# First inversion product on 128x128 block diagonals, with GpSimd-written level masks

## The edit

The mask tiles LM become 128x128 per block instead of 128x64. A new tile LVL holds the five level masks as block diagonals (zeros off the diagonal); VectorE fills it at the start of the stage with a memset and two copies. GpSimd reads each matrix twice (broadcast) and multiplies by LVL, so it writes 128x1024 elements where it wrote 128x512. inverse_left is one 128x128 matmul a block instead of two 64x64. The score products of a beat follow inverse_left instead of being interleaved with it.

```diff
-        LM = [[at(f"LM{x}{n}", 64 + 4 * x + 2 * n, [CB, HC]) for n in range(2)] for x in range(2)]
+        LM = [[at(f"LM{x}{n}", 64 + 20 * x + 4 * n, [CB, P]) for n in range(2)] for x in range(2)]
+        LVL = at("LVL", 204, [LEVELS, P])
...
+            dve.memset(LVL[:], 0.0).then_inc(dr.sem, dr.step("zero levels"))
             dve.memset(SM[0][:], 0.0).then_inc(dr.sem, dr.step("m0"))
+            dve.wait_ge(dr.sem, dr.at("zero levels"))
+            for h in range(2):
+                masks = sqs[head(h), SQ_AT["lvl01"] * P:SQ_AT["lvl01"] * P + LEVELS * HC]
+                dve.tensor_copy(LVL[head(h), :, tok(h)], masks.rearrange("p (a b) -> p a b", a=LEVELS)).then_inc(dr.sem, dr.step("levels"))
...
-                for h in range(2):
-                    hs = head(h)
-                    mm = pe.matmul(PB[x][hs, tok(cb)], LM[x][(LEVELS * g + lv) % 2][hs, cb, :], GBZ[(2 * g + x) % 6][hs, cb, HC:P], start=True, stop=True)
+                mm = pe.matmul(PB[x][:, tok(cb)], LM[x][(LEVELS * g + lv) % 2][:, cb, :], GBZ[(2 * g + x) % 6][:, cb, HC:P], start=True, stop=True)
...
                 for n in range(CB):
                     if q:
                         inverse_left(*q, n)
-                    if m and n % 2 == 0:
-                        score_wide(*m, masked_bank(beat), n // 2)
+                for n in range(CB // 2):
+                    if m:
+                        score_wide(*m, masked_bank(beat), n)
...
+                if at_level == x == 0:
+                    pool.wait_ge(STEP["dve_rec"].sem, STEP["dve_rec"].at("levels"))
...
-                pool.tensor_tensor(LM[x][at_level % 2][:], LL[j % 4][:], level(lv), ALU.mult).then_inc(pc.sem, pc.step(("lm", j, lv)))
+                pool.tensor_tensor(LM[x][at_level % 2][:].rearrange("p c (a b) -> p c a b", a=2), LL[j % 4][:].unsqueeze(2).to_broadcast([P, CB, 2, HC]),
+                                   twice(LVL[:, lv, :]).unsqueeze(1).to_broadcast([P, CB, 2, HC]), ALU.mult).then_inc(pc.sem, pc.step(("lm", j, lv)))
```

More of the change, by code:

```diff
@@ L533, in every @@
             return ap.unsqueeze(1).to_broadcast([P, CB, HC])
-        def level(lv):
-            return every(half_of(("lvl01", "lvl23", "lvl4id")[lv // 2], lv % 2))
         def pairs(ap):
```

## The computation

```python
def wkv7(r, w, k, v, a, b):
    # S_t = S_{t-1} diag(w_t) + (S_{t-1} a_t) b_t^T + v_t k_t^T ;  y_t = S_t r_t
    def step(S, inp):
        r_t, w_t, k_t, v_t, a_t, b_t = inp
        sa = jnp.einsum('bhvk,bhk->bhv', S, a_t)
        S = S * w_t[:, :, None, :] + sa[..., None] * b_t[:, :, None, :] + v_t[..., None] * k_t[:, :, None, :]
        y = jnp.einsum('bhvk,bhk->bhv', S, r_t)
        return S, y
```

## Baseline

| | |
|---|---|
| time, median of 3 runs | 2006.71 us (2004.17 to 2009.91) |
| time of the profiled execution | 2008.5 us |
| its span | 2006.6 us |
| TensorE busy | 1906.9 us (95%) |
| VectorE, ScalarE, GpSimd busy | 1139.9, 771.7, 221.6 us |
| instruction fetch queues q8 and q14, 225 to 380 us | 43 packets, 0.68 MB |
| L2294, first product, 1280 MATMUL records | 221.3 to 386.6 us |
| L2922, level mask on GpSimd, 40 of 128x512 | 1274 ns each, 28.6 us of waits for L2294 |

### Profiler output for the unedited kernel

The page is one execution under the profiler, slowest core; times in us unless marked ns, Lnnn a source line. Parts: engine busy times, 40 slices in busy tenths (PEclk is TensorE's granted clock), DMA queues, the critical chain, the costliest instruction groups (busy, mean ns, idle before and its releaser), DMA issues.

```text
span 2006.6 us, 34728 instructions
## 1 busy us (share of the span) xinstructions
PE 1906.9 (95%) x14308; PEld 1532.7 (76%) x14308; DVE 1139.9 (57%) x1749; ACT 771.7 (38%) x1255; POOL 221.6 (11%) x178
## 2 busy tenths in 40 slices
PE   7999966789999999998999999999999999999997
PEld 3877766667788787765778787877888788888885
DVE  6789755474444434567484746576554366566323
ACT  6777333334232212447532222235243244444211
POOL 1000344200201202014110202020000010000001
PEclk9999999999999999999999999999999989999999
DMA  5420000232332232220344454535520222322421
GB/s 196 139 84 32 3 4 4 84 131 95 93 96 92 77 114 79 98 69 33 126 147 159 148 180 143 208 126 169 156 77 32 74 84 90 110 94 84 152 89 42
DMA packets 61000, 201.44 MB, mean 100 GB/s; under 512 B 8000, under 2 KB 11200, under 8 KB 59584
## 3 DMA queue, kind: packets, MB, share of 16 engines
q1 hardware_dynamic: 60096, 192.93, 28.9%
q10 hardware_dynamic: 768, 6.55, 1.0%
HBM read 190.68 MB, written 6.42 MB: 98 GB/s over the span
## 4 chain that ended last, share of the span: by engine, by line
PE 70%; issue 19%; DVE 6%; POOL 2%; ACT 2%; DMA 0%; DVEq 0%; POOLq 0%; SPq 0%; ACTq 0%
PE bank L2097 17%; PE bank L2099 17%; PE bank L2098 17%; POOL HS L2958 2%; PE bank L2294 2%; PE bank L2302 1%; DVE HR L1682 1%; DVE wlo L1292 1%; PE bank L2265 1%; PE bank L2618 1%; PE bank L2604 1%; PE bank L2781 1%; DVE ADS L1668 1%; PE bank L2638 1%; PE bank L2104 1%
## 5 line engine op out<-in xcount | busy, mean ns | idle before, releaser
L1292 DVE TENSOR_TENSOR wlo<-raw,whi 128x1024 fp32r<-128x1024 f32 x270 | 327.4, 1223 | 568.9 <-ACT whi L741 567.7
L741 ACT ACTIVATE whi<-raw 128x1024 fp32r<-128x1024 f32 x270 | 282.2, 1057 | 708.5 <-PE bank L2099 691.9
L2097 PE MATMUL bank<-inh,whi 128*128 128x512 f32 x1200 | 470.8, 392 | 1.9 <-DVE inl L1559 1.6
L2099 PE MATMUL bank<-inh,wlo 128*128 128x512 f32 x1200 | 467.1, 389 | 0.0
L2098 PE MATMUL bank<-inl,whi 128*128 128x512 f32 x1200 | 467.0, 389 | 0.0
L2097 PEld LDWEIGHTS bank<-inh,whi 128*128 128x128 f32 x1200 | 225.3, 188 | 58.4 <-issue 6.6
L2099 PEld LDWEIGHTS bank<-inh,wlo 128*128 128x128 f32 x1200 | 225.2, 188 | 47.0
L2098 PEld LDWEIGHTS bank<-inl,whi 128*128 128x128 f32 x1200 | 225.3, 188 | 46.7 <-issue 0.7
L2097 PE MATMUL bank<-hidh,whi 128*128 128x512 f32 x576 | 228.6, 397 | 8.2 <-DVE HR L1682 5.4
L2099 PE MATMUL bank<-hidh,wlo 128*128 128x512 f32 x576 | 224.5, 390 | 0.0
L2098 PE MATMUL bank<-hidl,whi 128*128 128x512 f32 x576 | 224.3, 389 | 0.0
(11 more groups left out here) (423 smaller groups left out, 2818.4 us busy)
## 6 DMA issues: line engine op xcount, KB each, us to landing
raw<-in_mlp_w SPq DMA_DIRECT2D x128, 512.0 KB, 3.6
ADW<-in_w_ada SPq DMA_DIRECT2D x32, 768.0 KB, 5.0
raw<-in_w_up SPq DMA_DIRECT2D x44, 512.0 KB, 3.5
raw<-in_w_in SPq DMA_DIRECT2D x28, 512.0 KB, 3.6
raw<-in_a_w_rkv SPq DMA_DIRECT2D x24, 512.0 KB, 3.4
raw<-in_w_down SPq DMA_DIRECT2D x22, 512.0 KB, 3.4
raw<-in_a_wo SPq DMA_DIRECT2D x8, 512.0 KB, 7.7
raw<-in_b_wq SPq DMA_DIRECT2D x8, 512.0 KB, 3.3
```

The costliest lines, as they stand in the source:

```text
L741: act.activation(whi[u % SLOTS][:, :], raw[u % SLOTS][:, :], ACT.Copy).then_inc(w_hi, 1)
L1292: dve.tensor_tensor(lo[:, :], r[:, :], h[:, :].bitcast(F32), ALU.subtract).then_inc(w_lo, 1)
L2097: pe.matmul(o, w[:, wc], xh, start=start, stop=False)
L2099: return pe.matmul(o, r[:, wc], xh, start=False, stop=stop)
```

## Forecast, written ahead of the run

TensorE, working its queue in order, was taken to pace the inversion stage. About 2 us at the start, 16 in the first ten beats and +4.5, +4.5, +3.5 later sum to +31 us: 2037 us, range 2017 to 2055.

## Measured

Run time went up by 1.3%.

The changed kernel took 2031.85 us (median of 4 runs, 2030.36 to 2034.88) against 2006.66 us (median of 4 runs): ratio 1.0126, 95% interval 1.0107 to 1.0146, so 25 us slower.

The account below looks back on a forecast made before the run.

Parts of the forecast that it names:

- First ten beats: Beats 0 to 10 of the chunk-matrix inversion: 17 us more TensorE work, about 16 of it exposed.
- A beat without scores: Inversion beat with the first product alone: 0.85 us longer, plus two tile changes at 0.1 us each.
- Beats with scores: 28 of 40 inversion beats: from 0.98 to 2.66 us as scores no longer hide, plus two tile changes.
- The start: Start of the inversion: GpSimd's larger masks cost 2 us there; afterwards GpSimd keeps up.
- Two changes of tile shape a beat: TensorE switching between full-array and quadrant records in each inversion beat: an estimated 0.1 us each.
- The later beats: Three groups after the first ten beats: gaps swallow most added work, leaving +4.5, +4.5 and +3.5 us.
- the 31 us forecast: Sum over the inversion stage: start, first ten beats and later groups, +31 us, giving 2037 us.
- The step: Later groups of ten: 12 to 15 us work and 2 us switches added to 27.4, giving 44 against 40.
- the saved instructions an eighth: TensorE's issue gaps come with the number of instructions and would shrink by an eighth; part of the 1998 us case.
- The upper bound: Whole kernel at 2055 us if TensorE's gaps in the inversion can't absorb work.
- The strongest way to the other side: Inversion: full-array loads at quadrant speed, 0.06 us a record, gaps an eighth smaller: 1998 us; not slower 0.11 (faster 0.07, same 0.04).

## Review

### Why the prediction was right, and where a term was off

The prediction was 2037 us (range 2017 to 2055), slower with a chance of 0.89; measured were 2031.85 us, 25 us more than before. The main cause is the load of 128 columns per record of the first product, a full-array product (all 128 rows and columns of TensorE's array) where two products had used a quadrant each. The 16 full-array records take 1.93 us a beat, where both heads' 32 quadrant records, with the score products beside them in the other two quadrants, took 0.98 us. When the changed kernel loaded only 64 of the 128 columns, with the instructions otherwise the same in number, rows and moved columns, 16 records took 1.15 instead of 2.00 us and the kernel 2011.56 us: 20 of the 25 us went. The Trainium skill ("TensorE: Matmul & The Clock Gate", LDWEIGHTS) says that a weight load takes the number of columns over 1.2 in ns, an estimate of 107 for 128 and 53 for 64, and that rows don't matter; the runs come 8 and 9 ns above it, with 115 and 62 ns from record to record.

- First ten beats: +17 us of work, 16 of them exposed, was forecast; they went from 31.8 to 48.1 us, +16.3. That the two agree so closely is in part luck: 1.6 of the 16.3 us come from a fall of TensorE's granted clock in the first beat (6.54 us instead of 4.93), which was not forecast, and the array's own part is 14.7 us. A beat without scores went from 3.06 to 4.07 us, where the forecast made +1.05 (its own figures, 1.8 less 1.04 and two changes of shape, give +0.96). Beats with scores went to 4.56 or 4.93 us, +1.5 to +1.9 where +1.88 was forecast. The last 0.3 to 0.4 us of the scores run beside the second product; where narrow score products follow, they start only behind the scores, and the beat is the longer one. Set behind the quadrant products alone, with nothing else changed, the scores cost 3.5 us in these ten beats.
- The start: +2 us was forecast for the slower masks, and the first beat's copy came 2.0 us later, but that is luck too. The first product began 1.2 us later (behind a wait of 1.73 us for the first mask), and 0.8 us is its own greater length. With the new masks alone, and TensorE reading only their diagonal quadrants, the first product began 0.4 us later and the kernel took 2009.27 us (ratio 1.0016, 1.0003 to 1.0029), so GpSimd is not the cause.
- Two changes of tile shape a beat at 0.1 us each: alternating full-array and score products gave 0.12 us each at full clock. The Trainium skill ("TensorEngine Tiling (Array Packing)", Key Properties) says that changing the tiling mode drains TensorE; the 0.12 us at each change fit that.
- The later beats are the term that was mis-sized: +4.5, +4.5 and +3.5 us, 12.5 in all, were forecast, and +0.3, -0.3 and +2.5 us were measured. One execution scatters here: with the new masks alone, TensorE's instructions unchanged, these 29 beats took 127.4 us instead of 132.6, and against that the changed kernel's 135.1 us are +7.7. By either the term was too large, by 5 to 10 us, and it is what puts the 31 us forecast above the 25 us measured. The step took a window of 40 us for ten beats ("giving 44 against 40"). Ten of these beats last 47.7 us and hold about a fifth more gaps. Scaled so, TensorE's busy 27.4 us of 40 becomes 32.7, and with the 14 to 17 us of added work and switches it is 47 to 50 against 47.7. The same window made the saved instructions an eighth, where by beats they are a tenth (320 of some 3070 in ten beats). The mechanism, that gaps swallow the work, held: TensorE's idle time in 260 to 300 us fell from 12.6 to 2.4 us.
- The upper bound: 2055 us was given for the case that the gaps can't absorb work. The forecast's own terms, 2 us at the start, 16 to 17 in the first ten beats and 14 to 17 in each of three later groups, add up to 2067 to 2077 us. The case didn't come about, so the slip cost nothing.
- That the gaps are the supply of instructions was assumed, not argued. It was then shown: with one head's first product left out, which ran beside the other's and so freed no array time, TensorE had 1216 instructions fewer and the kernel took 1994.13 us (ratio 0.9942). 15.2 of the 18.3 us that the stage lost lie in beats 10 to 30, which fell from 47.7 to 39.8 and from 47.7 to 40.4 us. So the changed kernel, with as few instructions, gained an estimated 5 to 8 us per ten beats there in supply, and the array, now the slower of the two, took it back.
- Not forecast: +5.4 us behind the stage, where the program is unchanged. Over the profiled executions of seven kernels, all alike behind the stage, that part took 1619.8 us (the kernel before) to 1625.9 us (scores moved behind the quadrant products, nothing else). The 5.4 us lie within this scatter and are not shown to be an effect of the change. Part of it may be the clock: in the changed kernel the granted clock was 0.50 in 427 to 435 us and 0.71 and 0.73 in the 2 us on either side, in the kernel before 0.86, 0.50 and 0.78 in the three stretches of 2 us from 398 to 404 us.

The strongest way to the other side, that full-array records come at the quadrants' pace, failed at 0.115 us a record; what it said of the gaps, that they shrink with fewer instructions, was right.

### What to carry to other kernels

Two 64x64 products on the diagonal quadrants are not two half-used slots: they load and move in parallel, and leave two more quadrants for other work (0.98 us for eight blocks with 16 score records beside them). Merging them into one block-diagonal 128x128 product halves the instructions, but with 64 moved columns the load of 128 columns (0.115 us) becomes the pace. Fewer instructions help only where their supply is the limit and the array then stays below it; here it didn't even there, and no stretch of ten beats got more than 0.3 us shorter. Before counting a saving per beat, tell by stage which of the two limits holds: gaps called issue at a steady step that doesn't care what stands between them point to supply, and leaving out instructions that cost no array time tests it. And size a stretch by its beats, not by the window in which it was read.

### What the runs showed of the hardware

- TensorE's instructions come in packets of 256 (1280 fewer gave 98 instead of 103 on q8), and in stretches of small products one lasted 3.5 to 4.2 us of the engine's time, with gaps of 0.4 to 1.6 us at that step. The Trainium skill ("Runtime: NRT & Kernel Launch", Instruction fetch mechanics) gives the same 256 instructions a block but calls the cost mostly hidden; here the gaps at that step left TensorE idle 12.5 of 40 us, and the measurement decides.
- TensorE's granted clock fell while it was busy without a gap (2.00 of 2.00 us in each of the next three rows). In the changed kernel it was 0.61 and 0.53 in 224 to 228 us, behind a wait of 1.73 us for the first mask and the first 16 full-array records (222.46 to 224.39 us), and 1.00 again from 228 us:

```profile
224.00:226.00 2.00, 2.00 (x21) 1.93 (x21) 0.00 (x0) 0.60 (x1) 2.00 (x2) 0.61 0.00 0
226.00:228.00 2.00, 2.00 (x37) 1.92 (x33) 1.31 (x2) 0.00 (x0) 2.00 (x1) 0.53 0.03 8
228.00:230.00 2.00, 2.00 (x13) 1.24 (x11) 0.69 (x1) 0.60 (x1) 2.00 (x2) 1.00 0.00 0
```

  With full-array and quadrant products alternating it fell at the same place and stayed at 0.50 (1.2 GHz) until 340 us:

```profile
332.00:336.00 4.00, 4.00 (x21) 2.78 (x21) 0.00 (x0) 0.00 (x0) 0.00 (x0) 0.50 0.00 0
336.00:340.00 4.00, 4.00 (x99) 3.76 (x100) 2.13 (x4) 0.80 (x2) 3.35 (x3) 0.50 0.01 4
340.00:344.00 4.00, 4.00 (x32) 2.88 (x32) 0.26 (x2) 0.78 (x2) 1.05 (x2) 0.90 0.00 0
```

  The kernel that loads half the columns from the third beat on, and is the same in the first two, shows the same fall (0.66 and 0.50 in 224 to 228 us). The kernel with the masks alone had the same wait (1.73 us, ending at 221.70) and no fall in 214 to 260 us. The wait alone is thus not the cause; what in the alternating products held the clock down stays open.
